# Chunked recurrence of an RWKV-7 mixer: triangles masked first, both inverse exchanges in flight, second merge moved into the first chunk

## The chip, the cores and the metric

The kernel runs on all 8 cores of one Trainium2 chip. Each core runs the same program on its own tables and writes 128 of the 1024 tokens; the cores do not wait for each other. The metric is the device time in microseconds (us) of the slowest core, the median of several runs.

## What is computed

The reference is an encoder of two layers on a sequence of 1024 tokens with 1024 features, in fp32: a Fourier mixer, a gated feed-forward with a convolution of width 3, an RWKV-7 mixer run in both directions, a second feed-forward, and a norm. The change lies in the recurrence of the RWKV-7 mixer:

```python
def wkv7_scan(r, w, k, v, a, bb):
    def step(state, inp):
        r_t, w_t, k_t, v_t, a_t, b_t = inp
        sa = jnp.einsum('zbhij,zbhj->zbhi', state, a_t)
        state = (state * w_t[..., None, :]
                 + sa[..., :, None] * b_t[..., None, :]
                 + v_t[..., :, None] * k_t[..., None, :])
        y_t = jnp.einsum('zbhij,zbhj->zbhi', state, r_t)
        return state, y_t
```

There are 2 directions (z) of 16 heads, each with a state of 64x64.

## The kernel before, in words

The program is a row of stages, each a block of five engine programs that ends with a barrier of all engines: Fourier mixer, first feed-forward, projections, `states` (which walks the state up to this core's tokens), `recurrence` (this core's own 128 tokens), `own_output` and `own_feed_forward`. SP issues DMAs, PE multiplies, DVE and ACT move results out of PSUM, POOL is GpSimd. The order of work in `recurrence` is written out by hand, engine by engine, with semaphores between them (`s["..."]`). `after(eng, sem, count)` is a wait that is left out when the count is zero or less. Nothing of the next stage is issued until the barrier at the end of `recurrence`.

`recurrence` takes the 128 tokens as two chunks (`NCH` = 2) of 64 (`CH`), for 16 pairs (`NP`) of a direction and two heads; the two heads of a pair lie in the two halves of the 128 partitions. A pass over the 16 pairs is done as two groups g of 8, one PSUM bank each. For chunk n:

- PE `gram` (L2952) makes the products of keys in four pieces, and DVE `triangles` (L3102) masks each piece, four instructions a piece, into `G` and `LR`: 16 instructions a chunk. PE `turn` (L2962) transposes, and ACT copies the result into `BT`.
- The triangular system of each pair has four diagonal blocks of 16x16. SP's `exchange` sends them through HBM so that each of 128 partitions holds one block: 8 small DMAs out (L2864, `scr["blocks"]`), one back into `sub` (L2868). DVE `substitute` inverts all of them at once by 15 steps of a multiply (L3110) and a reduction (L3114), and copies the transpose into `invt` (L3116). SP writes `inv` and `invt` to HBM (L2871, L2873) and spreads them by 8 DMAs each into `DI` and `DIt` (L2882).
- PE `merge` (L2971, `wkv_pm<-wkv_F,wkv_DI`) multiplies `DI` with `F`, the blocks off the diagonal, which POOL makes (L2938, it waits for the merge before). ACT copies the product into `M`.
- PE `advance` then runs the chain of the chunk: X from the state (L2991), three rounds with `M` (`pe_u1`, `pe_u2`, `pe_u3`, L2971; after each, DVE adds X at L3123), one with `DIt` (`pe_u`); ACT copies that into `UV` by four instructions (L3070); `pe_s` (L3011) gives the new state, which DVE adds and decays (L3130, L3134) and ACT copies into the next `SV` (L3076); `pe_y` (L3021, L3024) gives the output, copied by ACT (L3080).

Before the change PE's order is merge(0), advance(0), merge(1), advance(1); DVE's is triangles(0), the first half of triangles(1), substitute(0), the rest of triangles(1), substitute(1), and then the adds of both chunks; SP's is exchange(0), exchange(1). One `sub`, `inv`, `invt`, `DI`, `DIt` and `M` serve both chunks, which is why exchange(1) holds its spreading until `pe_u` of chunk 0 is done:

```python
                    after(sp, s["pe_u"], 2 * n)
                    for dst, src in ((DI, "inverse"), (DIt, "inverse_t")):
```

and why `merge` waits for all 16 spreads of a chunk (`s["ir"]`).

Of the kernel before, what the change touches and what calls it, by code (L numbers as in the profile page):

```python
# [2800 lines left out]
def recurrence(nc, sems, old_sems, scr, pc, first, St, spare, G, BK, ask, y_o, before):  # L2801
# [7 lines left out]
    with Buffers(nc, "wkv", sems) as b:  # L2809
# [4 lines left out]
        sub = b.sb("sub", [P, 16, 16])  # L2814
        inv = b.sb("inv", [P, 16, 16])
# [4 lines left out]
        DIt = b.sb("DIt", [P, NP, CH])  # L2820
        invt = b.sb("invt", [P, 16, 16])
        U1, U2, U3 = (b.sb(f"U{i}", [P, NP, HD]) for i in range(3))
# [10 lines left out]
        names = ("mem", "in", "vt0", "vt1", "gram", "tri", "tr", "bt", "wr", "rd", "sub", "inv", "iw", "ir", "f", "pe_m", "m",  # L2833
                 "pe_x", "x", "pe_u1", "u1", "pe_u2", "u2", "pe_u3", "u3", "pe_u", "u", "vc", "pe_s", "sum", "st", "sv", "pe_y",
# [4 lines left out]
        MEM_MASK, MEM_IDN, MEM_DONE = 5, 7, 18  # L2839
# [3 lines left out]
        other = (HH, HL)  # L2843

        with nc.Block() as block:

            @block.sync
            def _(sp):
                def load(n, q):
                    after(sp, s["pe_x"], 2 * n - 2)  # L2850
                    after(sp, s["pe_y"], 2 * n - 2)
                    after(sp, s["pe_s"], 2 * n - 2)
                    after(sp, s["tr"], 4 * n - 4)
                    for hh in range(2):
# [4 lines left out]
                def exchange(n, q):  # L2859
                    for hh in range(2):  # L2860
                        sp.wait_ge(s["tri"], 16 * n + 16)
                        for k in range(NB):
                            p0 = HD * hh + 16 * k
                            sp.dma_start(scr["blocks"][hh, k].rearrange("j s t -> s j t"),  # L2864
                                         LR[q][p0:p0 + 16, :, 0, 16 * k:16 * k + 16]).then_inc(s["wr"], 16)
                    sp.wait_ge(s["wr"], 128 * n + 128)
                    after(sp, s["inv"], n)
                    sp.dma_start(sub[:, :, :].rearrange("p s t -> p (s t)"),  # L2868
                                 scr["blocks"].rearrange("h k j s t -> (h k j) (s t)")).then_inc(s["rd"], 16)
                    sp.wait_ge(s["inv"], n + 1)  # L2870
                    sp.dma_start(scr["inverse"].rearrange("h k j s t -> (h k j) (s t)"),  # L2871
                                 inv[:, :, :].rearrange("p s t -> p (s t)")).then_inc(s["iw"], 16)
                    sp.dma_start(scr["inverse_t"].rearrange("h k j s t -> (h k j) (s t)"),  # L2873
                                 invt[:, :, :].rearrange("p s t -> p (s t)")).then_inc(s["iw"], 16)
                    sp.wait_ge(s["iw"], 32 * n + 32)

                    after(sp, s["pe_u"], 2 * n)
                    for dst, src in ((DI, "inverse"), (DIt, "inverse_t")):
                        for hh in range(2):
                            for k in range(NB):  # L2880
                                p0 = HD * hh + 16 * k
                                sp.dma_start(dst[p0:p0 + 16, :, 16 * k:16 * k + 16],  # L2882
                                             scr[src][hh, k].rearrange("j s t -> s j t")).then_inc(s["ir"], 16)

                for n in range(NCH):
                    load(n, n % 2)
                for n in range(NCH):
                    exchange(n, n % 2)

            @block.gpsimd  # L2890
            def _(pool):
# [8 lines left out]
                for hh in range(2):  # L2900
                    for f in range(2):
# [7 lines left out]
                ordered(lambda: pool.memset(inv[:, :, :], 0.0))  # L2909
                ordered(lambda: pool.affine_select(out=inv[:, :, :], in_=inv[:, :, :], compare_op=ALU.not_equal,  # L2910
                                                   fill=1.0, base=0, pattern=[[-1, 16], [1, 16]],
                                                   channel_multiplier=0))
# [6 lines left out]
                for t in (DI, DIt):  # L2919
                    ordered(lambda t=t: pool.memset(t[:, :, :], 0.0))  # L2920
# [22 lines left out]
            def _(pe):  # L2943
# [30 lines left out]
                def merge(n):  # L2974
                    pe.wait_ge(s["ir"], 256 * n + 256)
                    pe.wait_ge(s["f"], n + 1)
                    pe.wait_ge(s["bt"], 4 * NCH)
                    for g in range(2):
                        small(lambda h, k: pm[h, g, k, :], lambda h, k: DI[h, 8 * g + k, :],
                              lambda h, k: F[h, 8 * g + k, :]).then_inc(s["pe_m"], 1)  # L2980

                def advance(n, q, landed):
# [13 lines left out]
                    for out, ps, left, right, need in (("pe_u1", pm, M, X, "x"), ("pe_u2", pq, M, U1, "u1"),  # L2996
                                                       ("pe_u3", pm, M, U2, "u2"), ("pe_u", pq, DIt, U3, "u3")):
# [41 lines left out]
                pe.wait_ge(s["mem"], MEM_DONE)  # L3039
                for n in range(NCH):  # L3040
                    merge(n)
                    advance(n, n % 2, 64 * (n // 2 + 1))

            @block.scalar
            def _(act):
# [7 lines left out]
                def merged(n):  # L3053
                    for g in range(2):
                        gs = slice(8 * g, 8 * g + 8)
                        act.wait_ge(s["pe_m"], 2 * n + g + 1)

                        after(act, s["pe_u"], 2 * n)
                        act.copy(M[:, gs, :], pm[:, g, :, :]).then_inc(s["m"], 1)

                def advanced(n, q):
# [4 lines left out]
                    for g in range(2):  # L3066
                        gs = slice(8 * g, 8 * g + 8)
                        act.wait_ge(s["pe_u"], 2 * n + g + 1)
                        for hh in range(2):
                            act.copy(UV[q][half[hh], gs, hh, :], pq[half[hh], g, :, :]).then_inc(s["u"], 1)  # L3070
# [16 lines left out]
                act.copy(before[:, :, :].rearrange("p z k -> p (z k)"), pg[:, 0, 0, 0:NP]).then_inc(s["before"], 1)  # L3087
                for n in range(NCH):
                    merged(n)
                    advanced(n, n % 2)  # L3090

            @block.vector
            def _(dve):
# [31 lines left out]
                def advanced(n):  # L3125
# [39 lines left out]
def program(nc, io, out):  # L3165
# [4 lines left out]
        "blocks": (2, CH // 16, NZ * KT, 16, 16), "inverse": (2, CH // 16, NZ * KT, 16, 16),  # L3170
        "inverse_t": (2, CH // 16, NZ * KT, 16, 16)}.items()}
# [214 lines left out]
```

## Time and profile before

| | us |
|---|---|
| median of 3 runs (1949.12 to 1960.73) | 1959.23 |
| the profiled execution | 1963.01 |
| its span on the slowest core (core 1) | 1961.3 |
| spans of the 8 cores | 1936.1 to 1961.3 |
| `recurrence` on core 1, from 1684.6 to 1783.6 | 99.0 |

Over the span of core 1, PE is busy for 86%, DVE 52%, ACT 33% and POOL 20%. Times in the rows below are us from the start of the span of core 1. A row of a timeline merges instructions that run one behind another; its bracket tells how long the engine had been idle before them and what ended that. DMA rows of SP show the time that SP takes to issue them, not their transfer.

### The profile page before, as it was taken

The numbers are of one execution on the slowest core, as the hardware profiler recorded it, in microseconds if no ns is written. First come the engines' busy times: TensorE is split into PE (matmuls) and PEld (weight loads), VectorE is DVE, ScalarE is ACT, GpSimd is POOL, SyncE is SP. The second block draws the span as 40 slices with busy tenths as digits, with TensorE's granted clock in tenths as the row PEclk, the third lists the DMA queues.
The fourth block names the chain that finished last, engine by engine and source line by source line (L and its number), as shares of the span: only waits on it lengthen the run. The fifth ranks groups of instructions, "written<-read, shape, count | busy, mean of one in ns | idle before, by whom it ended". The sixth has DMA issues, their size and how long they took to land. (4 is left out here: it accounts for less than half of the span.)

```text
span 1961.3 us, 30603 instructions; the slowest of 8 cores (1936.1 to 1961.3 us)
## 1 busy us (share of the span) xinstructions
PE 1693.0 (86%) x12913; PEld 1400.7 (71%) x12913; DVE 1023.1 (52%) x1577; ACT 647.5 (33%) x1053; POOL 392.0 (20%) x274
## 2 busy tenths in 40 slices
PE   2988999999999999998699894778888987556898
PEld 1776878888888888886478772567677776456897
DVE  6454343444435343536899813765555558634354
ACT  4223222221222121223366513334444454112243
POOL 2142224222422341220000135111111110300000
PEclk9897789999999999999799995677777787577899
DMA  6042112102210221033324144111111120115695
GB/s 193 22 130 60 42 39 65 52 14 65 64 43 22 64 65 43 22 87 76 118 44 107 38 133 134 41 29 30 34 35 35 35 50 20 48 24 181 178 299 163
DMA packets 207226, 144.49 MB, mean 74 GB/s; under 512 B 106367, under 2 KB 189439, under 8 KB 207090
## 3 DMA queue, kind: packets, MB, share of 16 engines
q1 hardware_dynamic: 201938, 125.36, 23.5%
q0 software_dynamic: 5152, 17.18, 3.0%
q8 instruction: 102, 1.67, 0.4%
q14 instruction: 34, 0.28, 0.1%
HBM read 123.05 MB, written 19.47 MB: 73 GB/s over the span
## 5 line engine op out<-in xcount | busy, mean ns | idle before, releaser
L109 PE MATMUL f_up<-l_x_hi,f_w_hi 128*128 128x512 f32 x704 | 285.5, 406 | 3.7 <-DVE f_t L902 3.7
L110 PE MATMUL f_up<-l_x_lo,f_w_hi 128*128 128x512 f32 x704 | 284.5, 404 | 0.0
L111 PE MATMUL f_up<-l_x_hi,f_w_lo 128*128 128x512 f32 x704 | 284.4, 404 | 0.0
L893 DVE TENSOR_TENSOR f_up<-f_up,everywhere 128x1024 f32<-128x1024 f32 x44 | 54.1, 1230 | 295.7 <-PE f_up L111 295.7
L109 PEld LDWEIGHTS f_up<-l_x_hi,f_w_hi 128*128 128x128 f32 x704 | 137.0, 195 | 36.4 <-issue 4.5
L110 PEld LDWEIGHTS f_up<-l_x_lo,f_w_hi 128*128 128x128 f32 x704 | 137.1, 195 | 32.2 <-issue 0.3
L111 PEld LDWEIGHTS f_up<-l_x_hi,f_w_lo 128*128 128x128 f32 x704 | 136.9, 194 | 32.3
L725 ACT ACTIVATE f_t<-f_up,l_taps 128x1024 f32<-128x1024 f32 x44 | 53.1, 1206 | 323.3 <-DVE f_up L893 323.3
L109 PE MATMUL f_dn<-f_a_hi,f_wo_hi 128*128 128x512 f32 x352 | 138.9, 395 | 9.2 <-DVE f_a_lo L952 6.8
L795 POOL TENSOR_TENSOR f_w_lo<-l_ff_w,f_w_hi 128x1024 fp32r<-128x1024 f32 x42 | 109.2, 2620 | 162.1 <-ACT f_w_hi L717 162.1
L110 PE MATMUL f_dn<-f_a_lo,f_wo_hi 128*128 128x512 f32 x352 | 138.3, 393 | 0.0
L111 PE MATMUL f_dn<-f_a_hi,f_wo_lo 128*128 128x512 f32 x352 | 138.1, 392 | 0.0
L916 DVE TENSOR_TENSOR everywhere<-f_dn,everywhere 128x512 f32<-128x512 f32 x176 | 114.7, 683 | 23.5 <-PE f_dn L111 22.7
L899 DVE SCALAR_TENSOR_TENSOR f_t<-f_up,l_taps,f_t 128x1023 f32<-128x1023 f32 x44 | 56.4, 1281 | 115.7 <-ACT f_t L725 114.8
L801 POOL TENSOR_TENSOR f_a_lo<-f_t,f_a_hi 128x1024 fp32r<-128x1024 f32 x20 | 47.7, 2403 | 325.3 <-ACT f_a_hi L735 325.3
L717 ACT CAST f_w_hi<-l_ff_w 128x1024 fp32r<-128x1024 f32 x42 | 43.9, 1050 | 154.1 <-DMA l_ff_w<-ffn_in 153.9
L1771 ACT ACTIVATE st_SV<-st_pc,st_onward 64x64 f32<-64x64 f32 x208 | 63.9, 307 | 76.8 <-PE st_pc L2294 73.9
L2294 PE MATMUL st_pc<-st_SV,st_ops 128*64 128x64 f32 x448 | 45.2, 290 | 46.0 <-ACT st_SV L1771 23.4
L109 PEld LDWEIGHTS f_dn<-f_a_hi,f_wo_hi 128*128 128x128 f32 x352 | 67.0, 190 | 25.1 <-DVE f_a_lo L952 7.2
L111 PEld LDWEIGHTS f_dn<-f_a_hi,f_wo_lo 128*128 128x128 f32 x352 | 66.9, 190 | 14.1
L110 PEld LDWEIGHTS f_dn<-f_a_lo,f_wo_hi 128*128 128x128 f32 x352 | 67.0, 190 | 14.0
L2294 PEld LDWEIGHTS st_pc<-st_SV,st_ops 128*64 128x64 f32 x448 | 28.2, 169 | 61.9 <-ACT st_SV L1771 26.5
(559 smaller groups left out, 3555.1 us busy)
## 6 DMA issues: line engine op xcount, KB each, us to landing
l_ff_w<-ffn_in SPq DMA_DIRECT2D x44, 512.0 KB, 6.4
everywhere<-ffn_in SPq DMA_DIRECT2D x16, 1024.0 KB, 14.9
f_wo<-ffn_out SPq DMA_DIRECT2D x11, 1024.0 KB, 5.0
l_ff_wo<-ffn_out SPq DMA_DIRECT2D x11, 1024.0 KB, 15.7
l_ff_w<-ffn_in SPq DMA_DIRECT2D x6, 1024.0 KB, 13.8
l_mix_w<-w_rkv SPq DMA_DIRECT2D x10, 512.0 KB, 3.8
fn_x<-fnet_fold SPq DMA_DIRECT2D x8, 512.0 KB, 6.0
fn_xr<-x_feat SPq DMA_DIRECT2D x8, 512.0 KB, 4.6
```

The source lines that it names most:

```text
L109: pe.matmul(out, whi, xhi, start=first, stop=False)
L110: pe.matmul(out, whi, xlo, start=False, stop=False)
L111: return pe.matmul(out, wlo, xhi, start=False, stop=last)
L717: act.copy(w_hi[u][i][:, :, :], w[i][:, :, :]).then_inc(s_whi, 1)
L725: act.activation(t[u][i][:, :].rearrange("p (a b) -> p a b", a=2), up[i][:, :, :], ACT.Identity, bias=c[:, bass.ds(k, 1), 3], scale=c[:, b ...
L795: pool.tensor_tensor(w_lo[u][i][:, :, :], w[i][:, :, :], f32(w_hi[u][i][:, :, :]), ALU.subtract).then_inc(s_wlo, 1)
L801: pool.tensor_tensor(a_lo[u][:, :], t[u][1][:, :], f32(a_hi[u][:, :]), ALU.subtract).then_inc(s_alo, 1)
L893: dve.tensor_tensor(flat, flat, rstd[:, :], ALU.mult).then_inc(s_scl, 1)
L899: dve.scalar_tensor_tensor(t[u][i][:, 1:S], flat[:, 0:S - 1], c[:, bass.ds(k, 1), 0], t[u][i][:, 1:S], ALU.mult, ALU.add).then_inc(s_conv, 1)
L916: dve.tensor_tensor(h[:, n, cc], dn[g % 4][:, :], h[:, n, cc], ALU.add).then_inc(s_add, 1)
L1771: act.activation(SV[q][half[hh], n + 1, hh, :], pc[half[hh], :], ACT.Copy, scale=onward[half[hh], t, n:n + 1]).then_inc(s["carry"], 1)
L2294: mm = pe.matmul(pc[half[hh], :], ops[q][:, n, hh, :], SV[q][:, n, hh, :], start=True, stop=True)
```

## The change

- DVE masks all of triangles(1) ahead of substitute(0), and runs both substitutions one behind the other.
- The 8 small DMAs that send the blocks out are split, 4 on SP and 4 on ACT (`send_half`). `sub`, `invt` (now the same memory as `sub`), `inv`, `DI`, `DIt`, the HBM buffers and their semaphores are there once for each chunk; `M` of chunk 1 is `DI[0]`, and `U3` is `U1`.
- SP sends the blocks of both chunks, then: results of substitution 0 out, `DI[0]` in, results of substitution 1 out (a wait for DVE), `DIt[0]`, `DI[1]`, `DIt[1]`.
- `merge` waits for its 8 `DI` spreads alone; `pe_u` waits for the `DIt` ones. merge(1) stands between `pe_u` and `pe_s` of chunk 0.
- `UV` is copied half by ACT and half by DVE, two instructions each.
- POOL fills two more tiles and one more identity ahead of its copies.

```diff
-        DI = b.sb("DI", [P, NP, CH])
+        DI, DIt = ([b.sb(f"{n}{i}", [P, NP, CH]) for i in range(2)] for n in ("DI", "DIt"))
...
-        M = b.sb("M", [P, NP, CH])
+        M = (b.sb("M", [P, NP, CH]), DI[0])
+        invt = sub
...
+        def send_half(eng, n, hh):
+
+            eng.wait_ge(s["tri"], 16 * n + 16)
+            for k in range(NB):
+                p0 = HD * hh + 16 * k
+                eng.dma_start(scr["blocks"][n, hh, k].rearrange("j s t -> s j t"),
+                              LR[n][p0:p0 + 16, :, 0, 16 * k:16 * k + 16]).then_inc(s[f"wr{n}"], 16)
...
+                    send_half(sp, n, 0)
+                    take_in(n)
+                sp.wait_ge(s["mem"], MEM_DONE)
+                put_back(0)
+                spread(0, DI, "inverse", "ir")
+                put_back(1)
+                spread(0, DIt, "inverse_t", "irt")
+                spread(1, DI, "inverse", "ir")
+                spread(1, DIt, "inverse_t", "irt")
...
-                    pe.wait_ge(s["ir"], 256 * n + 256)
+                    pe.wait_ge(s[f"ir{n}"], 128)
...
+                        if out == "pe_u":
+                            pe.wait_ge(s[f"irt{n}"], 128)
...
+                    if n + 1 < NCH:
+                        merge(n + 1)
...
-                        pe.wait_ge(s["u"], 4 * n + 2 * g + 2)
+                        pe.wait_ge(s["u"], 2 * n + g + 1)
+                        pe.wait_ge(s["uv"], 2 * n + g + 1)
...
-                        for hh in range(2):
-                            act.copy(UV[q][half[hh], gs, hh, :], pq[half[hh], g, :, :]).then_inc(s["u"], 1)
+                        act.copy(UV[q][HL, gs, 0, :], pq[HL, g, :, :]).then_inc(s["u"], 1)
+                    if n + 1 < NCH:
+                        merged(n + 1)
...
+                    send_half(act, n, 1)
...
+                        dve.tensor_copy(UV[q][HH, gs, 1, :], pq[HH, g, :, :]).then_inc(s["uv"], 1)
...
-                triangles(1, 1, range(4))
-
-                dve.wait_ge(s["mem"], MEM_DONE)
+                triangles(1, 1, range(8))
+                dve.wait_ge(s["mem"], MEM_INV)
                 substitute(0)
-                triangles(1, 1, range(4, 8))
                 substitute(1)
```

On SP, from the first blocks sent out to the end of the stage, before (`wkv_LR` holds the masked triangles; all names with `scr_` are HBM):

```order
L2864 DMA scr_blocks<-wkv_LR 16x16x16 x8
L2868 DMA wkv_sub<-scr_blocks 128x256
L2871 DMA scr_inverse<-wkv_inv 128x256
L2873 DMA scr_inverse_t<-wkv_invt 128x256
L2882 DMA wkv_DI<-scr_inverse 16x16x16 x8
L2882 DMA wkv_DIt<-scr_inverse_t 16x16x16 x8
L2864 DMA scr_blocks<-wkv_LR 16x16x16 x8
```

The rest is the second exchange, in the same order. The same place after the change:

```order
L2850 DMA scr_blocks<-wkv_LR 16x16x16 x4
L2869 DMA wkv_sub<-scr_blocks 128x256
L2850 DMA scr_blocks<-wkv_LR 16x16x16 x4
L2869 DMA wkv_sub<-scr_blocks 128x256
L2875 DMA scr_inverse<-wkv_inv 128x256
L2875 DMA scr_inverse_t<-wkv_sub 128x256
L2883 DMA wkv_DI<-scr_inverse 16x16x16 x8
L2875 DMA scr_inverse<-wkv_inv 128x256
L2875 DMA scr_inverse_t<-wkv_sub 128x256
L2883 DMA wkv_DIt<-scr_inverse_t 16x16x16 x8
L2883 DMA wkv_DI<-scr_inverse 16x16x16 x8
L2883 DMA wkv_DIt<-scr_inverse_t 16x16x16 x8
```

The blocks of chunk 1 moved ahead of everything that comes back from the first substitution, and the second pair of writes stands between `DI` and `DIt` of chunk 0.

On PE, from merge(0) to `pe_s` of chunk 0, before (`wkv_pm` and `wkv_pq` are PSUM, `l_own` holds X, `everywhere` holds `G`):

```order
L2971 MATMUL wkv_pm<-wkv_F,wkv_DI 64x64 x32
L2991 MATMUL wkv_pq<-wkv_SV,everywhere 64x64 x32
L2971 MATMUL wkv_pm<-l_own,wkv_M 64x64 x32
L2971 MATMUL wkv_pq<-wkv_U,wkv_M 64x64 x32
L2971 MATMUL wkv_pm<-wkv_U,wkv_M 64x64 x32
L2971 MATMUL wkv_pq<-wkv_U,wkv_DIt 64x64 x32
L3011 MATMUL wkv_pq<-wkv_UV,wkv_BT 64x64 x32
```

After the change:

```order
L2981 MATMUL wkv_pm<-wkv_F,wkv_DI 64x64 x32
L3002 MATMUL wkv_pq<-wkv_SV,everywhere 64x64 x32
L2981 MATMUL wkv_pm<-l_own,wkv_M 64x64 x32
L2981 MATMUL wkv_pq<-wkv_U,wkv_M 64x64 x32
L2981 MATMUL wkv_pm<-wkv_U,wkv_M 64x64 x32
L2981 MATMUL wkv_pq<-wkv_U,wkv_DIt 64x64 x32
L2981 MATMUL wkv_pm<-wkv_F,wkv_DI 64x64 x32
L3027 MATMUL wkv_pq<-wkv_UV,wkv_BT 64x64 x32
```

The second row that reads `wkv_F` and `wkv_DI`, merge(1), came up from behind `pe_y` of chunk 0 to a place ahead of its `pe_s`.

## Rows read from the trace of the kernel before

**Rows 1.** Windows of core 1: busy us of each engine, granted clock, DMA share, GB/s.
```profile
core 1: us, PE busy (x) PEld busy (x) DVE busy (x) ACT busy (x) POOL busy (x), PEclk, DMA share, GB/s
1684.60:1783.60 99.00, 61.95 (x1408) 59.33 (x1408) 52.83 (x115) 22.97 (x39) 17.93 (x24) 0.73 0.16 28
1783.60:1961.00 177.40, 147.75 (x1092) 140.59 (x1092) 82.47 (x155) 54.36 (x87) 1.26 (x9) 0.88 0.75 227
```

**Rows 2.** Timeline of PE: start, us, engine line op out<-in, idle before.
```profile
1726.31 3.68 PE L2971 MATMUL wkv_pm<-wkv_F,wkv_DI 64*64 64x64 f32 x64 [3.21 <-issue]
1729.91 3.00 PE L2991 MATMUL wkv_pq<-wkv_SV,everywhere 128*64 128x64 f32 x64
1732.85 2.08 PE L2971 MATMUL wkv_pm<-l_own,wkv_M 64*64 64x64 f32 x64
1742.71 3.39 PE L2971 MATMUL wkv_pq<-wkv_U,wkv_M 64*64 64x64 f32 x64 [7.78 <-DVE wkv_U L3123]
...
1762.75 3.59 PE L2971 MATMUL wkv_pm<-wkv_F,wkv_DI 64*64 64x64 f32 x64 [6.32 <-DMA wkv_DIt<-scr_inverse_t]
1766.27 2.08 PE L2991 MATMUL wkv_pq<-wkv_SV,everywhere 128*64 128x64 f32 x64
...
1774.36 2.08 PE L2971 MATMUL wkv_pq<-wkv_U,wkv_DIt 64*64 64x64 f32 x64
1776.78 2.36 PE L3011 MATMUL wkv_pq<-wkv_UV,wkv_BT 128*64 128x64 f32 x64 [0.34 <-ACT wkv_UV L3070]
```

**Rows 3.** Timeline of DVE: triangles(1), then both substitutions.
```profile
1697.82 0.69 DVE L3102 TENSOR_TENSOR everywhere<-wkv_pg,wkv_mask 64x512 f32<-64x512 f32 x1 [0.39 <-PE wkv_pg L2952]
...
1702.51 0.69 DVE L3102 TENSOR_TENSOR wkv_LR<-wkv_pq,wkv_mask 64x512 f32<-64x512 f32 x1
1704.58 0.16 DVE L3110 TENSOR_TENSOR wkv_prod<-wkv_inv,wkv_sub 128x1 f32<-128x1 f32 x1 [1.38 <-DMA wkv_sub<-scr_blocks]
...
1713.69 0.38 DVE L3116 COPY wkv_invt<-wkv_inv 128x256 f32<-128x256 f32 x1
...
1718.78 0.69 DVE L3102 TENSOR_TENSOR wkv_LR<-wkv_pq,wkv_mask 64x512 f32<-64x512 f32 x1
1731.64 0.89 DVE L3110 TENSOR_TENSOR wkv_prod<-wkv_inv,wkv_sub 128x1 f32<-128x1 f32 x1 [12.16 <-DMA wkv_sub<-scr_blocks]
...
1741.46 0.38 DVE L3116 COPY wkv_invt<-wkv_inv 128x256 f32<-128x256 f32 x1
```

**Rows 4.** Timeline of SP: time of issue.
```profile
1697.45 3.74 SPq L2864 DMA_DIRECT2D scr_blocks<-wkv_LR  x8
1702.47 0.34 SPq L2868 DMA_DIRECT2D wkv_sub<-scr_blocks  x1
...
1716.32 3.74 SPq L2882 DMA_DIRECT2D wkv_DI<-scr_inverse  x8
1720.10 4.33 SPq L2882 DMA_DIRECT2D wkv_DIt<-scr_inverse_t  x8
...
1754.87 4.67 SPq L2882 DMA_DIRECT2D wkv_DIt<-scr_inverse_t  x8
```

**Rows 5.** DMA issues of the stage: count, KB each, median us from issue to landing.
```profile
scr_blocks<-wkv_LR SPq DMA_DIRECT2D x16, 16.0 KB, 1.7
wkv_sub<-scr_blocks SPq DMA_DIRECT2D x2, 128.0 KB, 2.0
```

**Rows 6.** Timeline of ACT in chunk 1: the copies to `UV`, the last output copy.
```profile
1775.55 2.39 ACT L3070 COPY wkv_UV<-wkv_pq 64x512 f32<-64x512 f32 x4 [6.56 <-PE wkv_pq L2971]
...
1782.92 0.59 ACT L3080 COPY l_y<-wkv_py 128x512 f32<-128x512 f32 x1 [0.29 <-PE wkv_py L3024]
```

**Rows 7.** Timeline of POOL: one fill, and F of chunk 1.
```profile
1688.96 0.95 POOL L2920 MEMSET wkv_DI<- 128x1024 f32 x1
...
1730.16 2.36 POOL L2938 TENSOR_TENSOR wkv_F<-wkv_LR,wkv_off 128x1024 f32<-128x1024 f32 x1 [28.33 <-PE wkv_pm L2971]
```

**Rows 8.** Windows of core 1, columns as in rows 1: merge(0), and chunk 1.
```profile
1726.30:1729.90 3.60, 3.59 (x64) 3.49 (x64) 0.00 (x0) 0.59 (x1) 0.00 (x0) 0.50 0.24 27
1766.20:1783.60 17.40, 16.29 (x518) 15.58 (x512) 6.83 (x10) 7.72 (x13) 0.00 (x0) 1.00 0.01 3
```

More of the change, by code:

```diff
@@ L2813, in recurrence @@
         BT = [b.sb(f"BT{i}", [P, NP, 2, HD]) for i in range(2)]
-        sub = b.sb("sub", [P, 16, 16])
-        inv = b.sb("inv", [P, 16, 16])
+        sub = [b.sb(f"sub{i}", [P, 16, 16]) for i in range(2)]
+        inv = b.sb("inv", [P, 2, 16, 16])
         prod = b.sb("prod", [P, 16, 16])
-        DI = b.sb("DI", [P, NP, CH])
+        DI, DIt = ([b.sb(f"{n}{i}", [P, NP, CH]) for i in range(2)] for n in ("DI", "DIt"))
         F = b.sb("F", [P, NP, CH])
-        M = b.sb("M", [P, NP, CH])
-        DIt = b.sb("DIt", [P, NP, CH])
-        invt = b.sb("invt", [P, 16, 16])
-        U1, U2, U3 = (b.sb(f"U{i}", [P, NP, HD]) for i in range(3))
+        M = (b.sb("M", [P, NP, CH]), DI[0])
+        invt = sub
+        U1, U2 = (b.sb(f"U{i}", [P, NP, HD]) for i in range(2))
+        U3 = U1
         X, sum_ = (spare[:, i * NP * HD:(i + 1) * NP * HD].rearrange("p (j t) -> p j t", t=HD) for i in range(2))
@@ L2832, in recurrence @@
                           [pq[:, n, :, :].rearrange("p k c -> p (k c)") for n in range(2)])
-        names = ("mem", "in", "vt0", "vt1", "gram", "tri", "tr", "bt", "wr", "rd", "sub", "inv", "iw", "ir", "f", "pe_m", "m",
-                 "pe_x", "x", "pe_u1", "u1", "pe_u2", "u2", "pe_u3", "u3", "pe_u", "u", "vc", "pe_s", "sum", "st", "sv", "pe_y",
+        names = ("mem", "in", "vt0", "vt1", "gram", "tri", "tr", "bt", "wr0", "wr1", "rd0", "rd1", "sub", "inv", "iw0",
+                 "iw1", "ir0", "ir1", "irt0", "irt1", "f", "pe_m", "m", "uv", "pe_x", "x", "pe_u1", "u1", "pe_u2", "u2", "pe_u3", "u3", "pe_u", "u", "vc", "pe_s", "sum", "st", "sv", "pe_y",
                  "y", "ask", "before")
         s = {n: b.sem(f"s_{n}") for n in names}
-        MEM_MASK, MEM_IDN, MEM_DONE = 5, 7, 18
+        MEM_MASK, MEM_IDN, MEM_INV, MEM_DONE = 5, 7, 10, 21
         HL = slice(0, HD)
@@ L2857, in load, with take_in, put_back @@
                             sp.dma_start(SV[q][other[hh], z * KT:(z + 1) * KT, hh, :], vsrc[:, :, hh, :]).then_inc(s[f"vt{q}"], 16)
-                def exchange(n, q):
+                def take_in(n):
+                    sp.wait_ge(s[f"wr{n}"], 128)
+                    sp.dma_start(sub[n][:, :, :].rearrange("p s t -> p (s t)"),
+                                 scr["blocks"][n].rearrange("h k j s t -> (h k j) (s t)")).then_inc(s[f"rd{n}"], 16)
+                def put_back(n):
+                    sp.wait_ge(s["inv"], n + 1)
+                    for name, t in (("inverse", inv[:, n, :, :]), ("inverse_t", invt[n][:, :, :])):
+                        sp.dma_start(scr[name][n].rearrange("h k j s t -> (h k j) (s t)"),
+                                     t.rearrange("p s t -> p (s t)")).then_inc(s[f"iw{n}"], 16)
@@ L2860, in exchange, with spread @@
+                def spread(n, dst, name, landed):
+                    sp.wait_ge(s[f"iw{n}"], 32)
                     for hh in range(2):
-                        sp.wait_ge(s["tri"], 16 * n + 16)
                         for k in range(NB):
                             p0 = HD * hh + 16 * k
-                            sp.dma_start(scr["blocks"][hh, k].rearrange("j s t -> s j t"),
-                                         LR[q][p0:p0 + 16, :, 0, 16 * k:16 * k + 16]).then_inc(s["wr"], 16)
-                    sp.wait_ge(s["wr"], 128 * n + 128)
@@ L2867, in exchange @@
[L2867 to L2874, printed above, removed]
@@ L2875, in exchange @@
-                    sp.wait_ge(s["iw"], 32 * n + 32)
-                    after(sp, s["pe_u"], 2 * n)
-                    for dst, src in ((DI, "inverse"), (DIt, "inverse_t")):
-                        for hh in range(2):
[L2880 to L2883, printed above, removed]
+                            sp.dma_start(dst[n][p0:p0 + 16, :, 16 * k:16 * k + 16],
+                                         scr[name][n, hh, k].rearrange("j s t -> s j t")).then_inc(s[f"{landed}{n}"], 16)
@@ L2887, in _ @@
                 for n in range(NCH):
-                    exchange(n, n % 2)
+                    send_half(sp, n, 0)
[7 more added lines that the diff above has]
+                spread(1, DIt, "inverse_t", "irt")
             @block.gpsimd
@@ L2908, in _ @@
                                                    base=0, pattern=[[-1, P]], channel_multiplier=1))
[L2909 to L2912, printed above, removed]
+                ordered(lambda: pool.memset(inv[:, :, :, :], 0.0))
+                for n in range(2):
+                    ordered(lambda n=n: pool.affine_select(out=inv[:, n, :, :], in_=inv[:, n, :, :], compare_op=ALU.not_equal,
+                                                           fill=1.0, base=0, pattern=[[-1, 16], [1, 16]],
+                                                           channel_multiplier=0))
                 ordered(lambda: pool.memset(off[:, :], 1.0))
@@ L2918, in _ @@
                         channel_multiplier=-1))
-                for t in (DI, DIt):
+                for t in (*DI, *DIt):
                     ordered(lambda t=t: pool.memset(t[:, :, :], 0.0))
@@ L2993, in advance @@
                         mm.then_inc(s["pe_x"], 1)
-                    for out, ps, left, right, need in (("pe_u1", pm, M, X, "x"), ("pe_u2", pq, M, U1, "u1"),
-                                                       ("pe_u3", pm, M, U2, "u2"), ("pe_u", pq, DIt, U3, "u3")):
+                    for out, ps, left, right, need in (("pe_u1", pm, M[n], X, "x"), ("pe_u2", pq, M[n], U1, "u1"),
+                                                       ("pe_u3", pm, M[n], U2, "u2"), ("pe_u", pq, DIt[n], U3, "u3")):
+                        if out == "pe_u":
+                            pe.wait_ge(s[f"irt{n}"], 128)
                         for g in range(2):
@@ L3039, in _ @@
                 pe.wait_ge(s["mem"], MEM_DONE)
+                merge(0)
                 for n in range(NCH):
-                    merge(n)
                     advance(n, n % 2, 64 * (n // 2 + 1))
@@ L3056, in merged @@
                         act.wait_ge(s["pe_m"], 2 * n + g + 1)
-                        after(act, s["pe_u"], 2 * n)
-                        act.copy(M[:, gs, :], pm[:, g, :, :]).then_inc(s["m"], 1)
+                        act.copy(M[n][:, gs, :], pm[:, g, :, :]).then_inc(s["m"], 1)
                 def advanced(n, q):
@@ L3123, in solved, with advanced @@
                             dve.tensor_tensor(dst[:, gs, :], ps[:, g, :, :], X[:, gs, :], ALU.add).then_inc(s[done], 1)
-                def advanced(n):
+                def advanced(n, q):
+                    for g in range(2):
+                        gs = slice(8 * g, 8 * g + 8)
+                        dve.wait_ge(s["pe_u"], 2 * n + g + 1)
+                        dve.tensor_copy(UV[q][HH, gs, 1, :], pq[HH, g, :, :]).then_inc(s["uv"], 1)
                     for g in range(2):
@@ L3147, in _ @@
                     solved(n)
-                    advanced(n)
+                    advanced(n, n % 2)
 INPUTS = {
@@ L3169, in program @@
         "own_vt": (OWN, D),
-        "blocks": (2, CH // 16, NZ * KT, 16, 16), "inverse": (2, CH // 16, NZ * KT, 16, 16),
-        "inverse_t": (2, CH // 16, NZ * KT, 16, 16)}.items()}
+        "blocks": (2, 2, CH // 16, NZ * KT, 16, 16), "inverse": (2, 2, CH // 16, NZ * KT, 16, 16),
+        "inverse_t": (2, 2, CH // 16, NZ * KT, 16, 16)}.items()}
     scr["vrow"] = scr["vt"].rearrange("(s b) n -> s (b n)", b=2)
```

17 lines of the change are left out of this document (8 added, 9 removed).

## The prediction

> **What bounds the kernel now.** I read the windows first. `recurrence` is 99.0 us of core 1's 1961.3, at a mean granted clock of 0.73, with DMA engines busy for 16% [rows 1]: no resource is full, so the stage is a chain of waits. It stands between two barriers and no core waits for another, so a microsecond taken off this chain comes off the core's time.
>
> Then the timeline of PE. The chain falls into two parts at merge(0), 1726.31. Behind it PE waits twice. `pe_u1` is issued at 1732.85, but the next round starts at 1742.71, 7.78 us idle, "DVE wkv_U" [rows 2]. DVE explains that: it is inside substitution 1, which ends at 1741.84 (1741.46 + 0.38), and the adds of chunk 0 are queued behind it [rows 3]. That substitution began late, at 1731.64, since its blocks were sent only when SP was through with the first exchange. The second wait is 6.32 us ahead of merge(1) at 1762.75, for `DIt` of chunk 1 [rows 2], whose spreading SP holds back until chunk 0's `pe_u` is done. Both waits also cost clock: the 64 matmuls behind each take 3.39 and 3.59 us where the same ones take 2.08 in a run without gaps [rows 2]; the granted clock is 0.50, which is 1.2 GHz, in merge(0) and 1.00, 2.4 GHz, through chunk 1 [rows 8].
>
> **Ahead of merge(0).** The first half of triangles(1), eight instructions, takes 5.38 us (1697.82 to 1703.20); the second half now follows at once and ends at 1708.58. Before, it ran after substitution 0, until 1719.47 [rows 3]. Substitution 0 takes 9.49 us (1704.58 to 1714.07), so it ends at 1718.07, 4.0 later than before. From its end to the first spread SP took 2.25 us (1716.32), so `DI` starts at 1720.32; eight DMAs issue in 3.74, until 1724.06 [rows 4]. Before, merge(0) also waited for the eight of `DIt`, issued by 1724.43, and started 1.88 later; after the second exchange that landing time was 3.21 (1759.54 to 1762.75) [rows 2, 4]. So merge(0) starts between 1725.9 and 1727.3: 0.4 earlier to 1.0 later. The 4.0 lost on DVE is paid by the 4.3 of `DIt` that leaves SP's queue. I take 0.
>
> What hides here: the blocks. ACT's four DMAs are not in this trace. The nearest rows are SP's issues, 0.47 each (3.74 / 8) to 0.58 (4.67 / 8) [rows 4]; I take 0.47, as it is the same transfer. Even at the old pace `sub` is issued at 1702.47 and lands 2.0 later [rows 4, 5], while DVE now wants it at 1708.58: 4.1 us spare, so an issue on ACT could cost 1.9 us before it is felt. ACT only holds a tiny copy behind them. The blocks of chunk 1 leave at 1708.58 and take 1.9 to issue, 1.7 to land, then 0.3 and 2.0 for `sub` [rows 4, 5], some 6 with the waits: 1714.6, against 1718.07. POOL gets two more fills of 0.95 [rows 7], another fill and another identity, under 3 us in all; DVE now waits only for the fill of `inv`, and SP for the rest at 1718.
>
> **From merge(0) to the end of the stage.** Before: 1726.31 to 1783.51 (1782.92 + 0.59, the last output copy) [rows 2, 6], 57.20 us. Afterwards, all from [rows 2, 6]:
> - merge(0) and X of chunk 0, clock low and then rising, as before: 1732.85 - 1726.31 = 6.54.
> - Four rounds without a wait. In chunk 1, X and three rounds take 1774.36 - 1766.27 = 8.09, so 2.02 each: 8.08. DVE is free, as substitution 1 now runs from 1718.07 to 1727.56, and PE has no gap in which the clock could fall.
> - merge(1) at full clock: 2.02. The `UV` copies lie beside it.
> - `pe_s` and `pe_y` of chunk 0, as in chunk 1: 1782.92 - 1776.78 = 6.14.
> - Chunk 1 from X to the end: 1783.51 - 1766.27 = 17.24, less the 0.40 between the end of `pe_u`'s turn (1774.36 + 2.02) and `pe_s`: four `UV` copies take 2.39 on ACT, now two run on ACT beside two on DVE. DVE's copy of this shape is not in the trace; between nothing gained and 0.40 I take 0.40. 16.84.
>
> The sum is 39.62, a gain of 17.58. By what it consists of: 7.8 and 6.3 of waits, 1.3 and 1.6 of clock, 0.8 around the copies.
>
> The margins of that sum are on SP. Substitution 1 ends at 1727.56, its two writes issue by about 1728.4, then `DIt[0]` and `DI[1]` of eight each, 3.74 to 4.67 a series, and 1.88 to 3.21 to land [rows 4]. `DIt[0]` is there by 1734.0 to 1736.3, and `pe_u` wants it at 1738.9 (1726.3 + 6.54 + 3 x 2.02). `DI[1]` is there by 1737.8 to 1740.9, and merge(1) wants it at 1740.9. If it is late, PE is held in front of `pe_s`, and everything behind it is late by as much.
>
> **A rule of the Trainium skill against this order.** In the row where substitution 1 starts, the first multiply takes 0.89 us, against 0.16 for the same one in substitution 0, and ends at 1732.53 [rows 3]. POOL's F of chunk 1 runs from 1730.16 to 1732.52 [rows 7]. So DVE stood still until POOL was done. The Trainium skill, page "SBUF — State Buffer", section "Who interferes with whom", has that as an exclusive lock: a DVE instruction with two SBUF inputs and a GpSimd instruction that reads SBUF do not run together, and whichever issues first holds the other; by that rule, the trace agrees. It would speak against two substitutions in a row if F(1) fell into them: up to 2.36 us by POOL's row. F(1) waits for merge(0), which ends about 1729.9, after 1727.56; F(0) falls under the triangles, whose one tensor is in PSUM. So nothing is added to the sum.
>
> **The forecast.** The profiled run of 1963.01 would be 1945.4. It lay 3.8 above the median of 1959.23; the same gain from there gives 1941.6. That is 0.9%. About 1%, 19.6 us, is what a measurement of this kernel can tell from no change: its three runs span 11.6 us.
>
> **The rivals.**
> - *SP is late for merge(1).* For it: series of eight issue in 3.74 to 4.67, so one hiccup of 1 us in each of the two eats the margin, and four series and two writes now stand in one queue. Against it: at the slowest rows it only just arrives late. A series of 5.5 to 6 us twice makes merge(1) 2 to 3 us late and may cost the clock again (1.6). Gain 13 to 15: 1945.
> - *More than 1%.* The gain would have to be 19.6. For it: merge(0) 0.4 early, 0.3 of pipeline between `pe_y` and the next X that my 6.14 counts, a shorter gap ahead of the first exchange, and above all scatter. Against it: the chain has no further wait to give. 1938.
> - *The change doesn't do what it says*: substitution 0 ends 4.0 later, and if the landing of `DI` is what merge(0) waits for in any case at the slow 3.21, the first part loses 1.0. Gain 16.6, inside the forecast.
> - *Slower: the clock of the last stage.* `own_feed_forward` and `own_output` hold PE busy for 147.75 of 177.40 us at a granted clock of 0.88 [rows 1]. If a stage of PE work without gaps just ahead of it makes the chip grant less there, the price is 147.75 x (0.88 / c - 1). It eats the gain at c = 0.786 and decides for slower by 1% at 0.70: 1979. Against it: after the barrier `own_output` gives PE gaps as before, and chunk 1 already ran at 1.00 right ahead of it [rows 8].
>
> **How the numbers follow.** Forecast as it stands 0.53, SP late 0.15, both within 1%: same 0.68. More than 1%: faster 0.28. Slower 0.04. The forecast's own range is 1939 to 1944. The range that I give takes in SP late with a slow landing (1947) and the scatter of the runs on both sides, some 6 us: 1932 to 1952.
>
> **What would show it in the profile afterwards.** Right: no DVE-released wait ahead of the second round, all rounds of chunk 0 from `pe_u1` at 2.0 us; substitutions back to back, 19.0 us in all, their first multiplies at 0.16; merge(0) within 1 us of its old distance from the stage's start (41.7 us from 1684.6); merge(1) 2.0 us with no idle time ahead of it; a stage of 81 to 82 us at a clock near 0.78. Wrong: `sub` awaited at substitution 0, a wait for `DIt` or `DI` at `pe_u` or merge(1), a wait of `pe_s` for DVE's `UV` copies, or a granted clock below 0.85 in the last 177 us.

## The result and the profile after

The changed kernel takes 1933.78 us (median of 4 runs, 1929.6 to 1936.77) against 1958.64 for the kernel before in the same series: ratio 0.9881, 95% interval 0.9844 to 0.9918. Run again on another chip (c_after) the medians were 1944.12 and 1963.56, 19.4 us apart, and the ratio 0.9895, 0.9849 to 0.9941. In some executions of either kernel the cores of one die run at a lower granted clock and take longer (one of c_after: 2072.58 us, 0.77 to 0.78 on that die against 0.88 on the other), and they are left out of every comparison here. The profiled execution took 1936.77; its slowest core was core 3, span 1935.1.

Since cores do not wait for each other, one execution shows the stage `recurrence` eight times. I measured it on each core from DVE's first copy to POOL's first fill of the next stage:

| median of 8 cores, us | before | after | c_after |
|---|---|---|---|
| length of the stage | 99.3 (98.4 to 101.6) | 80.5 (79.4 to 84.4) | 80.4 (79.6 to 81.5) |
| start of merge(0), from the start of the stage | 42.1 | 40.65 | 40.5 |
| start of the stage in the span | 1671.4 (1664.1 to 1684.6) | 1671.6 (1663.2 to 1678.1) | 1671.1 (1658.8 to 1684.5) |

The stage gained 18.8 us. Its median start did not move. Between the two profiled executions the time fell by 26.2 us, and that is the slowest core's shorter stage (99.2 to 79.4) and its earlier start (1684.6 to 1678.1, 6.5 us). The medians of the first comparison fell by 24.9, those of c_after by 19.4, and there the mean over the eight cores fell by 17.7 (1947.1 to 1929.4).

Windows of core 3, columns as in [rows 1]; the stage, merge(0) to the end, and the last stages:

```profile
1678.10:1757.50 79.40, 57.00 (x1408) 54.70 (x1408) 54.67 (x119) 20.66 (x35) 20.59 (x27) 0.78 0.20 35
1718.56:1757.50 38.94, 37.93 (x1152) 36.90 (x1152) 18.15 (x29) 14.29 (x24) 2.35 (x1) 0.95 0.14 20
...
1757.50:1935.10 177.60, 147.75 (x1092) 140.62 (x1092) 82.45 (x155) 54.38 (x87) 1.26 (x9) 0.88 0.72 226
```

PE is busy for 37.93 of the 38.94 us behind merge(0). The last stages stand as in [rows 1], 177.6 us at 0.88. The timeline of PE, which answers to [rows 2]:

```profile
1718.56 3.68 PE L2981 MATMUL wkv_pm<-wkv_F,wkv_DI 64*64 64x64 f32 x64 [13.38 <-issue]
1722.17 2.37 PE L3002 MATMUL wkv_pq<-wkv_SV,everywhere 128*64 128x64 f32 x64
1724.47 2.08 PE L2981 MATMUL wkv_pm<-l_own,wkv_M 64*64 64x64 f32 x64
1726.57 2.08 PE L2981 MATMUL wkv_pq<-wkv_U,wkv_M 64*64 64x64 f32 x64
1728.59 2.08 PE L2981 MATMUL wkv_pm<-wkv_U,wkv_M 64*64 64x64 f32 x64
1730.61 2.08 PE L2981 MATMUL wkv_pq<-wkv_U,wkv_DIt 64*64 64x64 f32 x64
1732.50 2.06 PE L2981 MATMUL wkv_pm<-wkv_F,wkv_DI 64*64 64x64 f32 x64
1734.49 2.41 PE L3027 MATMUL wkv_pq<-wkv_UV,wkv_BT 128*64 128x64 f32 x63
```

No row behind the first has idle time ahead of it; the rows from `pe_u1` to merge(1) start 1.89 to 2.10 apart, and merge(1) takes 1.99 until `pe_s` starts. Core 3 is the slowest core and has the shortest stage of the eight, as it entered it last. DVE and SP, which answer to [rows 3] and [rows 4]:

```profile
1701.58 0.16 DVE L3125 TENSOR_TENSOR wkv_prod<-wkv_inv,wkv_sub 128x1 f32<-128x1 f32 x1
...
1710.97 0.15 DVE L3125 TENSOR_TENSOR wkv_prod<-wkv_inv,wkv_sub 128x1 f32<-128x1 f32 x1
...
1720.04 0.38 DVE L3131 COPY wkv_sub<-wkv_inv 128x256 f32<-128x256 f32 x1
```

```profile
1713.35 3.74 SPq L2883 DMA_DIRECT2D wkv_DI<-scr_inverse  x8
...
1721.30 5.02 SPq L2883 DMA_DIRECT2D wkv_DIt<-scr_inverse_t  x8
1726.36 4.66 SPq L2883 DMA_DIRECT2D wkv_DI<-scr_inverse  x8
```

Both first multiplies are short, and the substitutions are done 5.3 us before the first add wants DVE. `DI` of chunk 1 is issued by 1731.02, and merge(1) starts at 1732.50 with nothing to spare. On four of the eight cores merge(1) waited: 0.2, 0.5, 0.7 and, on core 0, 3.5 us. PE and SP of core 0:

```profile
1730.88 3.35 PE L2981 MATMUL wkv_pm<-wkv_F,wkv_DI 64*64 64x64 f32 x64 [3.54 <-DMA wkv_DI<-scr_inverse]
```

```profile
1716.12 6.13 SPq L2883 DMA_DIRECT2D wkv_DIt<-scr_inverse_t  x8
1722.29 4.89 SPq L2883 DMA_DIRECT2D wkv_DI<-scr_inverse  x8
```

That is the rival "SP is late": a series of 6.13, a wait of 3.54, the clock lost (3.35 for the 64 matmuls, 2.06 on core 3), and the longest stage of the eight, 84.4. It didn't set the time, since core 0 entered the stage 5.6 us before core 3. Core 1 has the second longest, 82.35: the last transfer of `DI` of chunk 0 landed 2.8 us after its series was issued, where core 3 needed 1.4, and merge(0) started at 42.3.

### The profile page after: what moved, and what is told of

Same layout as the page of the kernel before. It is cut to its first block and busy times, and to the rows that moved or that the text cites. A ratio compares the mean times of both kernels' runs of the same rounds, so it can differ in the third digit from the quotient of the medians.

```text
span 1935.1 us, 30609 instructions; the slowest of 8 cores (1918.1 to 1935.1 us)
## 1 busy us (share of the span) xinstructions
PE 1674.3 (87%) x12913; PEld 1380.8 (71%) x12913; DVE 1021.4 (53%) x1581; ACT 645.3 (33%) x1049; POOL 395.6 (20%) x277
## 5 line engine op out<-in xcount | busy, mean ns | idle before, releaser
L109 PE MATMUL f_up<-l_x_hi,f_w_hi 128*128 128x512 f32 x704 | 281.5, 400 | 3.9 <-DVE f_t L902 3.9
L110 PE MATMUL f_up<-l_x_lo,f_w_hi 128*128 128x512 f32 x704 | 280.4, 398 | 0.0
L111 PE MATMUL f_up<-l_x_hi,f_w_lo 128*128 128x512 f32 x704 | 280.3, 398 | 0.0
L2294 PE MATMUL st_pc<-st_SV,st_ops 128*64 128x64 f32 x448 | 45.2, 290 | 45.9 <-ACT st_SV L1771 23.4
```

The costliest lines, as they stand in the source:

```text
L109: pe.matmul(out, whi, xhi, start=first, stop=False)
L110: pe.matmul(out, whi, xlo, start=False, stop=False)
L111: return pe.matmul(out, wlo, xhi, start=False, stop=last)
L2294: mm = pe.matmul(pc[half[hh], :], ops[q][:, n, hh, :], SV[q][:, n, hh, :], start=True, stop=True)
```

## The experiments

The total time scatters by 10 us and more from run to run, so each kernel is read by the two stage numbers, medians over 8 cores of one execution (after the change: stage 80.5, merge(0) at 40.65). Edits are against the changed kernel, and each is priced with the others in place, so that the prices can't be added up. Code is shown in part.

| kernel | stage (range) | merge(0) at |
|---|---|---|
| u_tri | 87.4 (86.6 to 89.6) | 38.3 |
| u_merge | 80.8 (80.0 to 82.1) | 40.45 |
| u_set | 87.7 (87.2 to 89.6) | 40.6 |
| u_set_merge | 81.7 (80.7 to 83.9) | 40.6 |
| u_dit | 84.9 (83.0 to 86.3) | 45.4 |
| f_lock | 82.9 (82.0 to 84.0) | 42.7 |
| u_sp | 80.1 (79.2 to 81.1) | 40.7 |
| u_uv | 80.8 (80.4 to 81.8) | 40.8 |
| v_fast | 78.8 (77.0 to 82.9) | 38.4 |
| v_fast2 | 80.7 (80.1 to 83.2) | 39.9 |
| v_fast3 | 78.7 (77.9 to 82.3) | 38.3 |

**c_after**, the changed kernel again.

> The changed kernel once more, unaltered. In its first profile the stage recurrence is 79.4 us (1678.12 to 1757.5) against 99.2 before, a gain of 19.8, while the median time fell by 24.9 and the profiled one by 27.9. Theory: the change is worth the 19.8 of the stage, and the rest is scatter of the stages ahead of it; so the gain here is 19 to 21 us (ratio 0.989 to 0.991), the stage again 79.4 within 0.5. Rival: something ahead of or behind the stage became faster too; then the gain is 24 us or more again (ratio 0.988 or less) on this chip as well.

A gain of 19.4 us and a median stage of 80.4. The gain is the stage's, 18.9, and half a microsecond of scatter, so the theory holds. Two numbers of the expectation were not sound: the 79.4 was core 3's stage, the shortest of the eight (the median repeats within 0.1, 80.5 and 80.4), and the profiled time had fallen by 26.2, not 27.9.

**u_tri**, the triangles between the substitutions, on SP and on DVE.

```diff
                 spread(0, DI, "inverse", "ir")
+                send_half(sp, 1, 0)
+                take_in(1)
+                spread(0, DIt, "inverse_t", "irt")
                 put_back(1)
-                spread(0, DIt, "inverse_t", "irt")
...
-                triangles(1, 1, range(8))
+                triangles(1, 1, range(4))
                 dve.wait_ge(s["mem"], MEM_INV)
                 substitute(0)
+                triangles(1, 1, range(4, 8))
                 substitute(1)
```

> The second half of triangles(1) stands between the two substitutions again, with SP sending the blocks of chunk 1 and taking them in behind DI of chunk 0; all else as changed. Theory (masking first delays merge(0) but frees DVE for the adds of chunk 0): merge(0) starts 5 us earlier, 35 us after the start of the stage instead of 40.4; substitution 1 ends at 49 instead of 42, so the second round waits some 6 to 7 us for DVE and PE's clock falls; the stage is 3 to 4 us longer than 79.4. Rival (the place of the triangles is of no account, the gain came from the second set of buffers): the stage is as long as after the change or up to 2 us shorter.

6.9 us longer, about twice what I expected, and merge(0) came only 2.3 earlier instead of 5. POOL and then DVE on core 1 show one thing that I had left out:

```profile
1693.78 2.35 POOL L2949 TENSOR_TENSOR wkv_F<-wkv_LR,wkv_off 128x1024 f32<-128x1024 f32 x1
1718.12 2.36 POOL L2949 TENSOR_TENSOR wkv_F<-wkv_LR,wkv_off 128x1024 f32<-128x1024 f32 x1 [21.99 <-PE wkv_pm L2982]
```

```profile
1694.35 1.79 DVE L3126 TENSOR_TENSOR wkv_prod<-wkv_inv,wkv_sub 128x1 f32<-128x1 f32 x1 [0.21 <-DMA wkv_sub<-scr_blocks]
...
1718.32 2.18 DVE L3126 TENSOR_TENSOR wkv_prod<-wkv_inv,wkv_sub 128x4 f32<-128x4 f32 x1
```

One multiply of each substitution ends with POOL's F (1696.14 and 1696.13; 1720.50 and 1720.48). Over the eight cores substitution 0 took 1.7 us longer than after the change, and substitution 1 took 2.0 longer; the chain to the second round runs through both, so these 3.7 make up what the stage has above the 3 to 4 expected. Masking first also moves both substitutions out of POOL's way.

The lock explains 1.7 of the 2.7 us that merge(0) fell short. The rest is a second thing left out: PE makes a small product for the state (`l_ask`) ahead of merge(0), and that waits for all triangles of chunk 1. PE on core 1:

```profile
1710.91 3.58 PE L3053 MATMUL wkv_pg<-l_ask,l_first 64*64 64x1 f32 x64 [13.20 <-DVE wkv_LR L3119]
1714.35 3.58 PE L2982 MATMUL wkv_pm<-wkv_F,wkv_DI 64*64 64x64 f32 x64
```

merge(0) follows it without a gap, on every core at 38.3, and 2.9 us after the last issue of `DI`, where the changed kernel needs 1.5.

**f_lock**, which puts that contention into the changed kernel: F of chunk 1 in a tile of its own, made as soon as its triangles are masked.

```diff
+        F = (F, sum_)
...
-                    after(pool, s["pe_m"], 2 * n)
-                    pool.tensor_tensor(F[:, :, :], LR[n % 2][:, :, 0, :], ...
+                    pool.tensor_tensor(F[n][:, :, :], LR[n % 2][:, :, 0, :], ...
```

> F of chunk 1 has a tile of its own (the memory of sum_, idle then), so POOL makes it as soon as the triangles of chunk 1 are masked, which is when DVE starts substitution 0. Theory (a DVE multiply with two SBUF inputs and a POOL instruction that reads SBUF exclude each other, as seen where substitution 1 began before the change, and in the run u_tri, where first multiplies took 1.5 to 2.3 us and ended with POOL's F): one multiply of substitution 0 takes 2.2 to 2.5 us instead of 0.16 to 0.17, merge(0) starts 2.3 us later, the stage is 2 to 2.4 us longer than 80.5. Rival (the two only happened to coincide; the long multiply was a start after idle time): substitution 0 takes 9.5 us as before, and the stage is 80.5 within 0.5.

The theory holds, with the multiply a little shorter (2.03) than expected: substitution 0 is 1.9 us longer (11.3), merge(0) 2.0 later, the stage 2.4 longer. DVE on core 5; F runs from 1703.67 to 1706.02:

```profile
1703.62 0.16 DVE L3125 TENSOR_TENSOR wkv_prod<-wkv_inv,wkv_sub 128x1 f32<-128x1 f32 x1
1703.82 0.15 DVE L3129 TENSOR_REDUCE wkv_inv<-wkv_prod 128x1 f32<-128x1 f32 x1
1704.01 2.03 DVE L3125 TENSOR_TENSOR wkv_prod<-wkv_inv,wkv_sub 128x4 f32<-128x4 f32 x1
1706.08 0.16 DVE L3129 TENSOR_REDUCE wkv_inv<-wkv_prod 128x2 f32<-128x4 f32 x1
```

The reduction with its one SBUF input ran beside F, the multiply with two did not. An idle start is ruled out, as there is none here. The Trainium skill, page "SBUF — State Buffer", section "Who interferes with whom", says that a DVE instruction with two SBUF inputs contends with a GpSimd instruction that reads SBUF, and that one with at most one such input does not (outside the modes that use both ports). The trace agrees.

**u_merge, u_set, u_set_merge**: merge(1) at the start of chunk 1; a wait for `pe_u` ahead of chunk 1's spreads; both.

```diff
                 put_back(1)
                 spread(0, DIt, "inverse_t", "irt")
+                sp.wait_ge(s["pe_u"], 2)
                 spread(1, DI, "inverse", "ir")
```

> merge(1) and its copies stand at the start of chunk 1 again, all else as changed. Theory: PE needs its 2.0 us in either place and no wait remains in front of it, so only the overlap with the UV copies goes (PE had 0.4 us per chunk there): the stage is 0.4 to 0.6 us longer. Rival: the place inside chunk 0 is itself worth a good part of the gain, since at the start of chunk 1 the copies into M stand in the chain: 2 us or more longer.

> SP waits for pe_u of chunk 0 ahead of the DI spreads of chunk 1, as with one set of inverse buffers; merge(1) stays inside chunk 0. Theory: PE stands in front of pe_s until DI of chunk 1 has landed: pe_u ends 14.1 us after merge(0) starts, eight issues take 3.7 to 5.1 and land 1.5 to 3.2 later, so merge(1) waits 5.5 to 8 us and runs at the low clock (1.6 more): the stage is 7 to 9.5 us longer. Rival: the second set is not what mattered, DI of chunk 1 would be in time with a wait at another place: under 3 us longer.

> Both of the last two edits at once: SP waits for pe_u ahead of the DI spreads of chunk 1, and merge(1) stands at the start of chunk 1. The median stage over the 8 cores was 80.5 us after the change, 80.8 with merge(1) moved back alone, 87.7 with the wait alone. Theory: the wait alone cost 7 because PE stood in front of pe_s; behind pe_y merge(1) is wanted 6 us later, when DI has almost landed, so the stage is 81 to 83 us. Then the second set is worth 1 to 2 us at merge's old place, and what was won at merge(1) (6.3 of wait and 1.6 of clock) came mostly from no longer waiting for DIt as well. Rival: the second set is worth its 7 us wherever merge(1) stands: 87 us.

All three stages came out about as the theories had it (u_merge at 0.3 instead of 0.4 to 0.6, which the spread over the cores doesn't tell from nothing). The second set, that is, spreading that isn't held for `pe_u`, is worth 7.2 with merge(1) ahead of `pe_s`, and 0.9 behind `pe_y`. PE of core 6 in u_set, then in u_set_merge:

```profile
1738.41 3.68 PE L2982 MATMUL wkv_pm<-wkv_F,wkv_DI 64*64 64x64 f32 x64 [6.29 <-DMA wkv_DI<-scr_inverse]
```

```profile
1737.99 2.08 PE L2982 MATMUL wkv_pm<-wkv_F,wkv_DI 64*64 64x64 f32 x64 [1.36 <-DMA wkv_DI<-scr_inverse]
```

So, with `DIt` out of merge's wait, neither of the two edits that look largest in the code won much by itself. That most of what was won at merge(1) came from `DIt` leaving the wait, as the last expectation has it, does not follow. Without the hold, `DIt` of chunk 1 is in time for merge(1) at its old place too: in u_merge it had landed before merge(1) started on seven of eight cores, and 0.8 us after that on the eighth. SP and PE of core 2 there:

```profile
1716.84 5.45 SPq L2883 DMA_DIRECT2D wkv_DIt<-scr_inverse_t  x8
```

```profile
1725.33 2.08 PE L2981 MATMUL wkv_pm<-wkv_F,wkv_DI 64*64 64x64 f32 x64
```

The last spread is issued by 1722.29, 3.0 us ahead of merge(1). The wait before the change needed both the hold and `DIt`.

**u_dit**: `DIt` spread ahead of the second writes, both merges waiting for it.

```diff
                 spread(0, DI, "inverse", "ir")
+                spread(0, DIt, "inverse_t", "irt")
                 put_back(1)
-                spread(0, DIt, "inverse_t", "irt")
...
                     pe.wait_ge(s[f"ir{n}"], 128)
+                    pe.wait_ge(s[f"irt{n}"], 128)
```

> SP spreads DIt of chunk 0 right behind DI, ahead of the second pair of writes, and both merges wait for DI and DIt. Theory: merge(0) starts later by the eight issues of DIt, 3.7 to 5.1 us, and the stage is as much longer: 84 to 86 us over the 8 cores in the median, merge(0) at 44.5 to 46 us from the start of the stage instead of 40.5; merge(1) costs 0 to 4 more, if DIt of chunk 1 is late. Rival: merge(0) waits for a landing that DIt shares, so it starts within 1 us of 40.5 and the stage stays at 80.5.

merge(0) 4.8 later (45.4 against 40.65), the stage 4.4 longer: the theory holds. Leaving `DIt` out of the wait is what paid for the later substitution.

**u_sp** (all blocks on SP) and **u_uv** (all `UV` copies on ACT):

> All eight block DMAs of a chunk on SP, none on ACT, all else as changed. Theory: they are hidden. Before the change blocks issued by SP alone put the sub DMA 5.0 us behind the triangles and its landing 2.1 later; that is 20.0 us from the start of the stage for chunk 0, wanted at 23.4, and 30.5 for chunk 1, wanted at 32.8: the stage stays at 80.5 within 0.5. Rival: the blocks of chunk 1 are late for substitution 1, or the writes of chunk 0 queue behind them: 1 to 2 us longer.

> All four UV copies of a chunk on ACT again, all else as changed. Theory: in chunk 0 merge(1) covers them, in chunk 1 pe_s waits 0.3 to 0.4 us for them: the stage is 0.3 to 0.6 us longer than 80.5. Rival: the copies that ACT now does beside the M copies delay the state and with it chunk 1: 1.5 us longer or more.

80.1 and 80.8: the first is hidden, as expected; the second moved by 0.3, which the spread over the cores doesn't tell from nothing.

**v_fast, v_fast2, v_fast3**: versions meant to be faster. The part on DVE that they share:

```diff
-                triangles(1, 1, range(8))
+                triangles(1, 1, range(4))
+                triangles(1, 1, range(4, 8), slice(1, 2))
                 dve.wait_ge(s["mem"], MEM_INV)
                 substitute(0)
+                triangles(1, 1, range(4, 8), slice(0, 1))
                 substitute(1)
```

> A version meant to be faster than both. DVE masks the LR parts of the second half of triangles(1) first (4 instructions, 2.7 us) and the G parts between the substitutions; the DI and DIt spreads of chunk 0 and DI of chunk 1 are issued half by SP and half by ACT; ACT sends its half of the blocks of chunk 1 ahead of its copies; F of chunk 1 lies in the memory of sum_ and is made beside the G parts. Theory: substitution 0 starts 2.7 us earlier, at 20.8 us from the start of the stage, DI of chunk 0 takes 1.9 less to issue, so merge(0) starts at 36 instead of 40.5 and the stage is 4.5 us shorter, 76. Rival 1: SP and ACT issues slow each other and the split saves nothing: merge(0) at 38, stage 78. Rival 2: substitution 1 (until 42.4) is now late for the adds of chunk 0, wanted at 43: if anything delays it the second round waits and the clock falls, stage 79 or more.

> As v_fast3, with all of DI of chunk 0 issued by SP. Substitution 0 starts 1.9 us earlier than after the change, and nothing else ahead of merge(0) differs: merge(0) at 38.6 us from the start of the stage and the stage at 78.6 under theory B and theory A alike; it is the base from which v_fast3 shows what the split saves.

> v_fast with DI of chunk 0 still issued half by SP and half by ACT, but nothing right behind it: DIt of chunk 0 goes out on ACT behind the copies of X, DI of chunk 1 on SP alone. In v_fast the first DI issue and merge(0) lay 5.36 us apart, against 5.21 with one queue after the change: the split saved nothing. Theory A (the DIt spreads right behind shared the DMA engines with DI, whose landing went from a median of 1.9 us to 2.3 on SP and 2.9 on ACT): without them merge(0) comes 1 to 1.5 us earlier than in v_fast, at 37 to 37.5 us from the start of the stage, and the stage is 77 to 78. Theory B (two queues that issue small DMAs at once slow each other): merge(0) at 38.4 again, stage 78.8. In time against the kernel before: a gain of 21 us or more (ratio 0.989).

v_fast gained 1.7 in the stage, not 4.5. v_fast2, the base, missed too: substitution 0 started about 2 earlier, but merge(0) only 0.75, as its `DI` series took 4.5 to 5.2 us to issue on the eight cores, instead of 3.74. Its stage of 80.7 is no shorter than the changed kernel's, as `pe_u` of chunk 0 then waited 0.6 to 1.9 us on every core for `DIt`, which ACT issues behind the copies of X. On core 1 one of the eight issues took 1.49; in the half microsecond in which it began, the queues show an instruction load (one packet of 0.02 MB):

```profile
1708.78 1.49 SPq L2860 DMA_DIRECT2D wkv_DI<-scr_inverse  x1
```

```profile
q8 instruction: 1, 0.02, 13.4%
```

In all traces here together, a load began within 0.3 us before to 0.45 us after the start of 272 of SP's 313 issues of blocks, `DI` and `DIt` over 0.8 us long, and of 251 of the 4039 shorter ones. After the change it falls into the later series; the new order moved it into the one that merge(0) waits for. Against v_fast2, v_fast3's split saved 1.55 (39.9 to 38.3): the series took 2.8 us to issue instead of 4.8, but merge(0) started 2.1 after its last issue instead of 1.7. From issue to landing the medians of the cores are 2.2 us on SP and 2.6 on ACT, against 2.0 from SP alone; on core 3, the worst, 2.8 and 3.1. The Trainium skill, page "DMA: Bandwidth & Descriptors", section "Issuing engines are not separate DMA queues", says that several issuers save only the time to issue, which is usually small beside the DMA itself. The trace agrees with the first, but not with the second here: a series of eight takes 3.74 us to issue and 1.9 to land. Theory A of v_fast3 fell: the `DIt` spreads behind made no difference (38.4 and 38.3). Theory B's times came (38.3 and 78.7, expected 38.4 and 78.8), but not its reason, as the split did save. The median of v_fast3 is 1940.48 against 1958.60 before, a gain of 18.1 where I expected 21 or more; the ratio is 0.9894 (0.9845 to 0.9943). Its stage is 1.8 us shorter than the changed kernel's; in time the two cannot be told apart.

## Why the prediction was right or wrong

The time, 1933.78, lies in the range, 1.8 from its lower edge, 7.8 below the forecast of 1941.6 and outside the forecast's own 1939 to 1944, where I had the rival "more than 1%" at 0.28. That it still lies in the range is owed to the 6 us allowed for scatter. The mechanism was right; the size was short. In the stage I had 17.58 and it gave 18.8, so that it is 80.5 us long and not 81 to 82.

- *Ahead of merge(0)*, forecast 0 (0.4 earlier to 1.0 later), measured 1.4 earlier, also outside the "within 1 us" that was to show me right. This is the step that was mis-sized. On core 3 substitution 0 started 23.4 us into the stage where I had 24.0, as I kept a gap of 0.4 in triangles(1) that depended on PE (four of the eight cores still start it at 23.9), and merge(0) started 1.47 after the last issue of `DI` where I had 1.88 to 3.21. That the 4.0 lost on DVE is paid by `DIt` leaving the wait was right (u_dit).
- *From merge(0)*, forecast 39.62, measured 38.70 on core 3 to the last output copy: 5.91 for merge(0) and X (6.54), 8.03 for four rounds (8.08), 1.99 for merge(1) (2.02), 5.93 for `pe_s` and `pe_y` (6.14), 16.84 for chunk 1 (16.84). Core 3 is the best of the eight. Over all of them this part shrank by 17.35 (medians 57.20 and 39.85, up to the first fill of the next stage), against 17.58: what the stage gave beyond the forecast came ahead of merge(0).
- *What merge(1)'s wait was made of.* I laid the 6.32 us to the spreading held for `pe_u`. That is one of two causes, and either edit takes most of it. With the hold back and `DIt` out of the wait, 1.2 to 1.6 us of it are left (u_set_merge); with the hold gone, `DIt` would have been in time as well (u_merge). The second half is read from landings; no run has it by itself.
- *The margin on SP* held on four cores, was short by 0.2 to 0.7 us on three, and failed on one by 3.5, with the price given (its stage gained 14.9 on the median before).
- *The lock*: right that it costs nothing in the changed order. I had it only as a risk of that order. It cost the kernel before 0.7 us on the core shown, and it costs the order of u_tri, where only half of triangles(1) is masked first, 3.7: keeping clear of it is part of what masking first is worth.
- *The clock of the last stages* stayed at 0.88; that rival fell.
- *The rest of the 24.9*, some 6 us, is not in the changed stage: the eight cores entered it at the same median time, and in c_after it was 0.5. I had named scatter without giving it a size for the slowest core.

## What to carry to other kernels

In a chain of waits, count what each wait includes before adding buffers: taking eight transfers out of the wait at merge(0) was worth 4.4 us, and the second set of buffers 7.2 or 0.9, by where its consumer stood. Keep instructions with two SBUF inputs on DVE away from GpSimd work that reads SBUF, above all at the head of a serial chain. When each core is a sample, compare the stage over all of them; it could tell 1 to 2 us apart where the interval of the total time was 14 us wide.

## What was not expected

- Series of eight equal DMAs took 3.74 to 6.13 us to issue. The long issues in them mostly come with an instruction load (272 of 313). That the load is the cause was not tested.
- Small DMAs issued on two queues at once landed in 2.2 and 2.6 us instead of 2.0 (medians over the cores), and in 2.8 and 3.1 on one.
